# The router and the first gather of an expert layer, put in another order

## The chip, the cores and the metric

One core of a Trainium2 chip runs the whole program. The metric is the device time of one execution in microseconds (us), lower is better; it is given as the median of several runs. TensorE is called PE here, VectorE DVE, ScalarE ACT, GpSimd POOL, and SP is the engine whose queue issues the DMAs.

## The reference

The program is a two-layer backbone over 256 latent tokens with a prefix of 256 context tokens, 1024 wide, in float32. Layer 0 mixes tokens with a state-space scan and has a dense SwiGLU; layer 1 has windowed attention and, as channel mixer, the top-2-of-8 experts that this case is about. The layer's second half, for the latent tokens alone:

```python
h = modulate(rmsnorm(x, w), shift, scale)
def moe_swiglu(h, router, w1, w3, w2):
    logits = (t @ router).astype(F32)
    top_v, top_i = lax.top_k(logits, TOP_K)
    gates = jax.nn.softmax(top_v, axis=-1)
    ...
    for e in range(N_EXPERTS):
        out = out + combine[:, e:e + 1] * swiglu(t, w1[e], w3[e], w2[e])
x = x + gate * moe_swiglu(h, ...)
```

The eight experts have a hidden width of 3584; a final RMSNorm follows.

## The kernel before

The program is written engine by engine: each has one list of instructions that it works through in order, with semaphores between the lists. Nothing is scheduled by a compiler, so the order in the source is the order of execution. Activations lie transposed, 8 tiles of 128 features by tokens (`xT` the residual stream, `hT` the normalised input).

Every float32 weight or input that is multiplied at full rate is split into an upper half in the `fp32r` type, copied by ACT, and the remainder, subtracted by DVE; PE multiplies three times (upper by upper, lower by upper, upper by lower). The expert weights come as 336 units of 1 MB, in a fixed order, into ten buffers `w_raw`. SP issues units 0 to 3 early, units 4 to 9 when PE has used all dense weights, and each further one when PE has finished a unit (`w_used`). ACT's `high(n)` (L1601) makes `w_hi`, six buffers; DVE's `low(n)` (L2204) makes `w_lo` in place of `w_raw`.

The stretch that is changed lies between attention and experts. In order of the data:

- PE multiplies the attention output by four units of the output projection (`wo`, L665 to L667). DVE adds bias, gate and residual, two tiles per unit (L2194, L2198). ACT squares each tile (L1248), PE sums the squares (L621), ACT takes the root (L1254), DVE the reciprocal (L1703), PE spreads it over the partitions (L630), DVE multiplies (L1710) and ACT shifts and scales (L1265).
- PE makes the router's logits, eight matmuls with an output of 8 rows, one per tile (L1057). DVE copies them, PE transposes them to tokens by experts (L1071), DVE finds the two largest and the one-hot rows (L2216 to L2229), PE counts ranks with five small matmuls (L1077 to L1081), DVE makes the slot of each token (L2235 to L2237).
- PE also transposes the normalised input to token rows, four banks (`to_rows`, L1064), which ACT and DVE split (`h2_hi` L1669, `h2_lo` L2233; the profile drops the number and calls them h_hi and h_lo).
- PE spreads the channel mixer's gate over the partitions (L1084), ACT copies it to `gate_row` (L1672). PE transposes the residual to token rows (`residual`, L1190) and DVE copies it to the accumulator `macc` (L2309).
- DVE makes 0/1 masks `G_r` (L2260). PE gathers the tokens of experts 0 and 1 with them, 32 matmuls into four banks (`gather`, L1101). ACT and DVE split the gathered input (`x_high` L1607, `x_low` L2265), and `hidden` (L1118 to L1120) begins, 12 matmuls per weight unit.

Three waits order the end of that list in PE's program: ahead of the gate row for all four row splits, in `gather(0)` for the gate row's copy, and in `hidden` for all four banks of the lower input halves:

```python
pe.wait_ge(S["h2_low"], 4)
...
pe.wait_ge(S["h2_sb"], 5)
...
pe.wait_ge(S["xlo_done"], 4 * (E // 2) + 4)
```

On ACT the first two `high` come behind the norm, and on DVE the first two `low` come behind the masks.

## Time and profile before

| what | value |
|---|---|
| three runs | 2160.79, 2162.73, 2167.47 us (median 2162.73) |
| profiled execution: span from first to last instruction | 2161.0 us |
| PE busy | 2083.3 us, 96% |
| DVE, ACT busy | 1495.3 us (69%), 1209.1 us (56%) |
| moved by DMA | 510.06 MB, 236 GB/s on average |
| weight unit of an expert, issue to landing | 4.8 us (median of 336) |

For the profiled execution no other time than its span is known; it lies 1.73 us below the median. The profile has a page with shares of the span, and from the trace behind it views of a stretch: the chain of waits (the chain of work that ended last, with what released each step), busy time by window with the granted clock of PE (1.00 is 2.4 GHz), and the instructions of one engine in order of time. Line numbers (L1057) are those of the kernel before.

### The profile page before, as it was taken

What the parts mean: (1) busy time and instruction counts of PE and PEld (TensorE: products, weight loads), DVE (VectorE), ACT (ScalarE), POOL (GpSimd) and SP (SyncE); (2) the same over time, 40 slices, a digit from 0 to 9 for tenths busy, and PEclk for the clock granted to TensorE, in tenths of its full rate; (3) what the DMA queues carried; (4) which work ended last, traced back from release to release, by engine and by line L of the source; (5) the groups of instructions that cost most, each with busy time, mean ns of one, the idle gap of its engine ahead of it and who ended that gap; (6) DMA issues with size and microseconds to landing.
All of it is one profiled execution on the core that took longest, in us unless ns stands there. A gap on an engine that the chain in (4) does not pass through costs nothing.

```text
span 2161.0 us, 26609 instructions
## 1 busy us (share of the span) xinstructions
PE 2083.3 (96%) x11126; PEld 1674.4 (77%) x11126; DVE 1495.3 (69%) x1437; ACT 1209.1 (56%) x1258; POOL 64.0 (3%) x20
## 2 busy tenths in 40 slices
PE   7999999899899999989988999999999999999997
PEld 4788888777677777868677888888888888888885
DVE  3788888853423333225658879888888988888896
ACT  4656656632422222224656677667667676677764
POOL 0111122100000000000000000000000000000000
PEclk9999999999999999999999999999999999999998
DMA  8234444522244444222235999899999999899992
GB/s 320 100 145 179 181 161 165 185 78 98 100 179 170 156 162 174 98 103 100 98 127 217 367 367 351 335 358 360 368 350 343 352 361 353 340 366 347 368 358 101
DMA packets 71776, 510.06 MB, mean 236 GB/s; under 512 B 7969, under 2 KB 8353, under 8 KB 10977
## 3 DMA queue, kind: packets, MB, share of 16 engines
q1 hardware_dynamic: 71568, 508.15, 62.1%
q8 instruction: 90, 1.47, 0.3%
q14 instruction: 38, 0.30, 0.0%
q10 hardware_dynamic: 80, 0.13, 0.0%
HBM read 504.97 MB, written 3.28 MB: 235 GB/s over the span
## 4 chain that ended last, share of the span: by engine, by line
PE 83%; DVE 9%; ACT 3%; issue 2%; DMA 2%; SPq 0%; DVEq 0%; ACTq 0%
PE ps L1120 15%; PE ps L1118 15%; PE ps L1119 14%; PE ps L665 10%; PE ps L667 10%; PE ps L666 10%; DMA d_raw<-in_dense 1%; DVE area L1870 1%; PE ps L784 1%; PE ps L1150 1%; PE ps L677 1%; DVE area L1921 1%; DVE d_lo L1728 1%; PE ps L1181 1%; PE ps L1101 1%
## 5 line engine op out<-in xcount | busy, mean ns | idle before, releaser
L2204 DVE TENSOR_TENSOR w_lo<-w_raw,w_hi 128x2048 fp32r<-128x2048 f32 x336 | 748.4, 2287 | 46.5 <-ACT w_hi L1601 46.5
L1601 ACT ACTIVATE w_hi<-w_raw 128x2048 fp32r<-128x2048 f32 x336 | 624.8, 1917 | 72.0 <-PE ps L1120 70.7
L1728 DVE TENSOR_TENSOR d_lo<-d_raw,d_hi 128x2048 fp32r<-128x2048 f32 (+1 forms) x76 | 171.8, 2261 | 295.8 <-ACT d_hi L1301 295.8
L1118 PE MATMUL ps<-w_hi,x_hi 128*128 128x512 f32 x896 | 357.7, 399 | 3.3 <-DVE x_lo L2265 3.3
L1120 PE MATMUL ps<-w_hi,x_lo 128*128 128x512 f32 x896 | 355.8, 397 | 0.0
L1119 PE MATMUL ps<-w_lo,x_hi 128*128 128x512 f32 x896 | 351.1, 392 | 0.0
L1301 ACT ACTIVATE d_hi<-d_raw 128x2048 fp32r<-128x2048 f32 (+1 forms) x76 | 143.8, 1893 | 363.5 <-DMA d_raw<-in_dense 225.8
L665 PE MATMUL ps<-h_top,d_hi 128*128 128x512 f32 (+1 forms) x816 | 326.4, 400 | 16.3 <-DVE h_low L1720 10.6
L667 PE MATMUL ps<-h_top,d_lo 128*128 128x512 f32 (+1 forms) x816 | 319.0, 391 | 0.0
L666 PE MATMUL ps<-h_low,d_hi 128*128 128x512 f32 (+1 forms) x816 | 314.5, 385 | 0.0
L665 PEld LDWEIGHTS ps<-h_top,d_hi 128*128 128x128 f32 x816 | 155.4, 190 | 59.6 <-issue 22.4
L1120 PEld LDWEIGHTS ps<-w_hi,x_lo 128*128 128x128 f32 x896 | 168.2, 188 | 41.6
L1119 PEld LDWEIGHTS ps<-w_lo,x_hi 128*128 128x128 f32 x896 | 168.9, 189 | 40.4
L1118 PEld LDWEIGHTS ps<-w_hi,x_hi 128*128 128x128 f32 x896 | 168.4, 188 | 40.3 <-DVE x_lo L2265 3.6
L667 PEld LDWEIGHTS ps<-h_top,d_lo 128*128 128x128 f32 x816 | 155.2, 190 | 34.5
L666 PEld LDWEIGHTS ps<-h_low,d_hi 128*128 128x128 f32 x816 | 156.0, 191 | 32.6
L1118 PE MATMUL ps<-w_hi,h_hi 128*128 128x512 f32 x448 | 177.9, 397 | 1.4 <-DVE h_lo L2281 1.4
L1120 PE MATMUL ps<-w_hi,h_lo 128*128 128x512 f32 x448 | 177.4, 396 | 0.0
L1119 PE MATMUL ps<-w_lo,h_hi 128*128 128x512 f32 x448 | 175.3, 391 | 0.0
L1120 PEld LDWEIGHTS ps<-w_hi,h_lo 128*128 128x128 f32 x448 | 83.9, 187 | 20.7
L1119 PEld LDWEIGHTS ps<-w_lo,h_hi 128*128 128x128 f32 x448 | 84.2, 188 | 20.2
L1118 PEld LDWEIGHTS ps<-w_hi,h_hi 128*128 128x128 f32 x448 | 84.0, 188 | 20.3 <-DVE h_lo L2281 1.7
(299 smaller groups left out, 2485.4 us busy)
## 6 DMA issues: line engine op xcount, KB each, us to landing
w_raw<-in_experts SPq DMA_DIRECT2D x336, 1024.0 KB, 4.8
d_raw<-in_dense SPq DMA_DIRECT2D x120, 1024.0 KB, 5.9
area<-acum_rows SPq DMA_DIRECT2D x16, 1024.0 KB, 7.6
d_raw<-in_dense SPq DMA_DIRECT2D x4, 768.0 KB, 4.5
xT<-in_xt SPq DMA_DIRECT2D x4, 512.0 KB, 6.9
gate_rows<-area SPq DMA_DIRECT2D x4, 512.0 KB, 6.8
hT<-gate_rows SPq DMA_DIRECT2D x2, 1024.0 KB, 6.2
cst<-in_consts SPq DMA_DIRECT2D x2, 512.0 KB, 12.7
```

The costliest lines, as they stand in the source:

```text
L665: mm(o, w[0], v[0], start=first, stop=False)
L666: mm(o, w[0], v[1], start=False, stop=False)
L667: return mm(o, w[1], v[0], start=False, stop=last)
L677: last = mm(ps[6][c0:c0 + 32, 0:256], csT[:, k, :], d_raw[D_SLOT[n]][:, 256 * k:256 * k + 256], start=k < 4, stop=k >= 4)
L784: last = mm(o, l, r, start=n == 0, stop=n == len(steps) - 1)
L1118: mm(o, hi, w_hi[u % HIGH][:, a:a + 512], start=first, stop=False)
L1119: mm(o, hi, w_lo[u % RAW][:, a:a + 512], start=False, stop=False)
L1120: return mm(o, lo, w_hi[u % HIGH][:, a:a + 512], start=False, stop=last)
L1301: A(d_hi[si % D_HIGH][:, 0:w], d_raw[u][:, 0:w], ACT.Copy).then_inc(S["dhi_done"], 1)
L1601: A(w_hi[n % HIGH][:], w_raw[n % RAW][:], ACT.Copy).then_inc(S["whi_done"], 1)
L1728: TT(d_lo[u][:, 0:w], d_raw[u][:, 0:w], d_hi[si % D_HIGH][:, 0:w].bitcast(F32), ALU.subtract)\
L2204: TT(w_lo[n % RAW][:], w_raw[n % RAW][:], w_hi[n % HIGH][:].bitcast(F32), ALU.subtract)\
```

## The change

- PE spreads the gate row (`gate_spread`) ahead of the third of the four `wo` units, and ACT copies it ahead of the norm.
- ACT's `high(0)` and `high(1)` stand ahead of the norm's squares, DVE's `low(0)` and `low(1)` ahead of the last two residual tiles; `high(2)` stands ahead of `x_high(0)`.
- The residual's transposes stand around the spread of the norm, their copies behind DVE's products of the norm.
- The router's weights are padded from 8 to 32 columns per tile, and tile k's logits go to rows 32 (k mod 4) and on: four groups of columns of the PE array, two tiles each. A constant matrix `fold` then adds the groups while turning the logits.
- The order of the four row pieces changes to both token blocks of features 0 to 511, then both of the rest; DVE splits the first two ahead of the slots, the other two behind the masks. Gather 0 waits for two pieces, and from tile 4 on for all.
- Each pair of tiles of the gather releases its bank; `x_high` waits by bank, and expert 0's first part waits unit by unit for `x_lo`. Gather 0 writes other banks than before.
- The constants grow: the packed vectors from 536 to 728 columns, the table by 8.

```diff
+    for e in range(8):
+        c[e::32, C_FOLD + e] = 1.0
...
-    v[:, V_RW:V_RW + 64] = i["moe_router"][0].reshape(KT, P, E_N).transpose(1, 0, 2).reshape(P, 64)
+    v[:, V_RW:V_RW + 256].reshape(P, KT, 32)[:, :, 0:E_N] = i["moe_router"][0].reshape(KT, P, E_N).transpose(1, 0, 2)
...
+        RES_BANK = (4, 5, 1, 6)
+        GATHER_BANK = ((6, 7, 4, 5), (6, 7, 1, 3))
+        ROWS_OF = ((0, 0), (1, 0), (0, 1), (1, 1))
...
+            def gate_spread():
+                pe.wait_ge(S["o_fp"], 8)
+                for k in range(KT):
+                    last = mm(ps[4 + k // 4][:, (k % 4) * P:(k % 4) * P + P],
+                              modT[:, 1, 40 + k, 1:2].to_broadcast([P, P]), ident, start=True, stop=True)
+                last.then_inc(S["h2_ps"], 1)
             for j in range(4):
                 n = D_AT[("wo", j, 0)]
                 dense_wait(n)
+                if j == 2:
+                    gate_spread()
...
+            def logits(ks):
+                for k in ks:
+                    pe.wait_ge(S["n_h"], k + 1)
+                    c0 = 32 * (k % 4)
+                    last = mm(ps[0][c0:c0 + 32, 0:NLAT], rw[:, k, :], hT[:, k, 256:512], start=k < 4, stop=k >= 4)
+                return last
+            norm_sum(3, NLAT, 256)
+            pe.wait_ge(S["h2_sb"], 1)
+            residual(0)
+            norm_spread(3, NLAT)
+            residual(1)
+            logits(range(4))
             to_rows(0)
+            to_rows(1)
+            logits(range(4, KT)).then_inc(S["lg_ps"], 1)
             pe.wait_ge(S["rt_op"], 1)
             for tt in range(2):
-                last = pe.transpose(ps[0][:, 256 + 8 * tt:264 + 8 * tt], lgt[0:8, tt * P:tt * P + P], ident[0:8, 0:8])
+                last = mm(ps[0][:, 256 + 8 * tt:264 + 8 * tt], lgt[:, tt * P:tt * P + P], fold, start=True, stop=True)
...
-                    pe.wait_ge(S["h2_sb"], 5)
+                    pe.wait_ge(S["xt_sb"], 4)
                 for k in range(KT):
+                    if E == 0:
+                        pe.wait_ge(S["h2_low"], 4 if k >= 4 else 2)
...
-                last.then_inc(S["ga_ps"], 1)
+                    if k % 2:
+                        last.then_inc(S["ga_ps"], 1)
...
+                    if s == 0 and E == 0:
+                        pe.wait_ge(S["xlo_done"], i // 2 + 1)
...
             high(0)
             high(1)
+            act.wait_ge(S["h2_ps"], 1)
+            for hf in range(2):
+                last = A(gate_row[:, 512 * hf:512 * hf + 512], ps[4 + hf][:], ACT.Copy)
+            last.then_inc(S["h2_sb"], 1)
+            A(rs[:, 0:1], eps, ACT.Sqrt)
+            norm_act(3, 1, 3, lat=True)
...
+            high(2)
             x_high(0)
-            high(2)
...
+                if k == 6:
+                    low(0)
+                    low(1)
...
             norm_dve(3, lat=True)
+            turned(0)
+            turned(1)
...
+            h2_lower(0)
+            h2_lower(1)
             dv.wait_ge(S["rk_ps"], 1)
...
             masks(0, pos)
-            low(0)
-            residual(0)
-            low(1)
-            residual(1)
+            h2_lower(2)
+            h2_lower(3)
             x_low(0)
```

The order that results, with what each row waits for, at three places. First PE's list between the spread of the norm and the gather, before and now (`area,cst` is the norm's spread, `hT,col` the logits, `cst,hT` `to_rows`, `cst,xT` the residual, `cst,modT` the gate row, `G_r` the gather):

```order
L630 MATMUL ps<-area,cst 128x128 [waits n_rinv]
...
L1057 MATMUL ps<-hT,col 8x256 [waits n_h] x8
L1064 MATMUL ps<-cst,hT 128x128 x4
L1071 MATMUL ps<-cst 128x8 [waits rt_op]
...
L1064 MATMUL ps<-cst,hT 128x128 x12
L1077 MATMUL ps<-area,cst 128x8 [waits rt_op]
...
L1084 MATMUL ps<-cst,modT 128x128 [waits h2_low]
L1084 MATMUL ps<-cst,modT 128x128 x7
L1190 MATMUL ps<-cst,xT 128x128 x8
L1101 MATMUL ps<-G_r,h_hi 128x256 [waits h2_sb,g_op]
```

```order
L1075 MATMUL ps<-cst,xT 128x128 [waits h2_sb]
...
L637 MATMUL ps<-area,cst 128x128 [waits n_rinv]
...
L1075 MATMUL ps<-cst,xT 128x128 x8
L1094 MATMUL ps<-hT,col 32x256 [waits n_h] x4
L1085 MATMUL ps<-cst,hT 128x128 x8
L1094 MATMUL ps<-hT,col 32x256 [waits n_h] x4
L1108 MATMUL ps<-cst 128x8 [waits rt_op]
...
L1085 MATMUL ps<-cst,hT 128x128 [waits xt_sb]
...
L1114 MATMUL ps<-area,cst 128x8 [waits rt_op]
...
L1132 MATMUL ps<-G_r,h_hi 128x256 [waits h2_low,xt_sb,g_op]
```

Between the ranks and the gather nothing is left, and the residual stands around the spread; the gate row's eight matmuls are further up, ahead of a `wo` unit.

Second ACT's list around the norm, before and now (`xT` the squares, `hT` shift and scale, `w_hi` the weight splits):

```order
L1301 ACTIVATE d_hi_78<-d_raw_69 128x2048 [waits d_used,d_in2]
L1594 ACT_TABLE_LOAD
L1248 ACTIVATE area<-xT 128x256 [waits xres] x8
...
L1265 ACTIVATE hT<-hT,modT,alpha 128x256 [waits n_mul,alpha_done] x8
L1601 ACTIVATE w_hi_116<-w_raw_96 128x2048 [waits unit_in0]
L1601 ACTIVATE w_hi_117<-w_raw_97 128x2048 [waits unit_in1]
```

```order
L1320 ACTIVATE d_hi_78<-d_raw_69 128x2048 [waits d_used,d_in2]
L1618 ACTIVATE w_hi_116<-w_raw_96 128x2048 [waits unit_in0]
L1618 ACTIVATE w_hi_117<-w_raw_97 128x2048 [waits unit_in1]
L1685 ACTIVATE gate_row<-ps 128x512 [waits h2_ps]
...
L1687 ACT_TABLE_LOAD
L1267 ACTIVATE area<-xT 128x256 [waits xres] x8
```

The two weight splits and the copy of the gate row now stand ahead of the table load and the squares.

Third DVE's list at the last residual tiles, before and now (`ps,col,modT` and `xT` are bias and gate, then the sum; `w_lo` the weight splits):

```order
L2198 TENSOR_TENSOR xT<-xT,area 128x256 [waits at_y]
L2194 TENSOR_SCALAR area<-ps,col,modT 128x256 [waits xres,d_used]
...
L1703 RECIPROCAL area<-area 64x128 [waits n_rs]
L1710 TENSOR_TENSOR hT<-xT,ps 128x256 [waits n_bc]
...
L2216 COPY cst<-ps 8x256 [waits lg_ps]
```

```order
L2225 TENSOR_TENSOR xT<-xT,area 128x256 [waits at_y]
L2208 TENSOR_TENSOR w_lo_106<-w_raw_96,w_hi_116 128x2048 [waits whi_done]
L2208 TENSOR_TENSOR w_lo_107<-w_raw_97,w_hi_117 128x2048 [waits whi_done]
L2221 TENSOR_SCALAR area<-ps,col,modT 128x256 [waits xres,d_used]
...
L1729 TENSOR_TENSOR hT<-xT,ps 128x256 [waits n_bc]
...
L2233 COPY xT<-ps 128x2x256 [waits xt_ps] x4
L2248 COPY cst<-ps 128x256 [waits lg_ps]
```

Two splits stand in front of the last two tiles, and four copies of the residual between the norm's products and the copy of the logits.

## Rows read from the trace of the kernel before

**Rows 1.** Busy time by window, experts' stretch: PE, PEld, DVE, ACT, POOL, PEclk, DMA share, GB/s.

```profile
1153.00:2140.00 987.00, 983.58 (x4421) 798.73 (x4419) 854.15 (x525) 688.20 (x488) 0.00 (x0) 1.00 0.91 347
```

**Rows 2.** Chain of waits, logits to first expert: start us, us, engine, output, line, count.

```profile
1122.83 6.36 PE ps L1057 x16
...
1132.54 2.50 DVE h_lo L2233 x4
...
1135.08 3.68 PE ps L1084 x16
...
1138.78 1.09 ACT gate_row L1672 x2
...
1140.01 4.00 PE ps L1101 x32
...
1145.77 2.40 DVE x_lo L2265 x4
...
1148.22 0.51 PE ps L1118
```

**Rows 3.** Busy time by window, four stretches of the router and the first experts.

```profile
1122.00:1128.00 6.00, 5.17 (x13) 1.65 (x14) 2.40 (x8) 5.82 (x10) 0.00 (x0) 0.50 1.01 429
1134.50:1138.30 3.80, 3.23 (x15) 3.23 (x16) 3.70 (x9) 0.00 (x0) 0.00 (x0) 0.60 0.03 9
1148.20:1152.20 4.00, 3.98 (x11) 3.11 (x12) 3.72 (x11) 3.99 (x5) 0.00 (x0) 0.59 0.00 0
1152.20:1172.00 19.80, 19.80 (x87) 15.95 (x85) 15.66 (x8) 11.45 (x7) 0.00 (x0) 1.00 0.88 334
```

**Rows 4.** PE in order of time, second to third `wo` unit: start us, us, instruction.

```profile
1104.58 0.28 PE L667 MATMUL ps<-o_top,d_lo 128*128 128x256 f32 x1
1104.98 0.36 PE L665 MATMUL ps<-o_top,d_hi 128*128 128x256 f32 x1
```

**Rows 5.** ACT in order of time, norm to split of the gathered input [idle before <-releaser].

```profile
1106.89 1.28 ACT L1594 ACT_TABLE_LOAD   x1
...
1122.18 4.04 ACT L1265 ACTIVATE hT<-hT,modT,alpha 128x256 f32<-128x256 f32 x8 [2.30 <-DVE hT L1710]
1126.12 3.69 ACT L1601 ACTIVATE w_hi<-w_raw 128x2048 fp32r<-128x2048 f32 x2
...
1144.05 2.07 ACT L1607 ACTIVATE x_hi<-ps 128x512 fp32r<-128x512 f32 x4 [4.18 <-PE ps L1101]
```

**Rows 6.** DVE in order of time, last residual tiles to weight splits.

```profile
1116.64 0.54 DVE L2194 TENSOR_SCALAR area<-ps,col,modT 128x256 f32<-128x256 f32 x1 [3.76 <-PE ps L667]
...
1121.66 2.74 DVE L1710 TENSOR_TENSOR hT<-xT,ps 128x256 f32<-128x256 f32 x8 [0.80 <-PE ps L630]
1129.23 0.41 DVE L2216 COPY cst<-ps 8x256 f32<-8x256 f32 x1 [4.83 <-PE ps L1057]
...
1135.55 0.88 DVE L2260 TENSOR_SCALAR G_r<-cst,area 128x128 fp32r<-128x128 f32 x4
...
1139.23 1.29 DVE L2309 COPY xT<-ps 128x512 f32<-128x512 f32 x2 [0.61 <-PE ps L1190]
...
1153.30 15.51 DVE L2204 TENSOR_TENSOR w_lo<-w_raw,w_hi 128x2048 fp32r<-128x2048 f32 x7 [0.95 <-ACT w_hi L1601]
```

**Rows 7.** PE in order of time, layer 0: matmuls in four column groups behind full-width ones.

```profile
566.96 0.40 PE L667 MATMUL ps<-h_top,d_lo 128*128 128x512 f32 x1
567.28 1.07 PE L677 MATMUL ps<-d_raw,csT 128*32 128x256 f32 x16
```

**Rows 8.** PE in order of time, first and last of the five rank matmuls.

```profile
1132.56 0.39 PE L1077 MATMUL ps<-area,cst 128*128 128x8 f32 x2 [1.10 <-DVE area L2229]
...
1133.47 0.37 PE L1081 MATMUL ps<-area,cst 128*128 128x8 f32 x2
```

**Rows 9.** Busy time by window, start of the program.

```profile
5.00:30.00 25.00, 17.41 (x153) 9.11 (x154) 8.33 (x12) 12.22 (x18) 0.00 (x0) 1.00 1.01 412
```

**Rows 10.** SP in order of time, the first four weight units of the experts.

```profile
1029.38 2.09 SPq L585 DMA_DIRECT2D w_raw<-in_experts  x4
```

More of the change, by code:

```diff
@@ L484, in backbone @@
         iota8 = cst[:, C_IOTA8:C_IOTA8 + 8]
+        fold = cst[:, C_FOLD:C_FOLD + 8]
         def vc(row, n=1):
@@ L1051, in _, with residual @@
                 last.then_inc(S["d_used"], 1)
-            norm_sum(3, NLAT, 256)
-            norm_spread(3, NLAT)
-            for k in range(KT):
-                pe.wait_ge(S["n_h"], k + 1)
-                last = mm(ps[0][0:8, 0:NLAT], rw[:, k, :], hT[:, k, 256:512], start=k == 0, stop=k == KT - 1)
-            last.then_inc(S["lg_ps"], 1)
+            def residual(tt):
+                for hf in range(2):
+                    bank = RES_BANK[2 * tt + hf]
+                    for q in range(4):
+                        last = pe.transpose(ps[bank][:, q * P:q * P + P],
+                                            xT[:, 4 * hf + q, 256 + tt * P:256 + tt * P + P], ident)
+                    last.then_inc(S["xt_ps"], 1)
             def to_rows(n):
-                tt, hf = n // 2, n % 2
+                tt, hf = ROWS_OF[n]
+                if n >= 2:
+                    pe.wait_ge(S["xt_sb"], n - 1)
                 for q in range(4):
@@ L1081, in _ @@
             mm(ps[1][:, 16:24], ones, sel[:, 1, :], start=False, stop=True).then_inc(S["rk_ps"], 1)
-            pe.wait_ge(S["h2_low"], 4)
-            for k in range(KT):
-                last = mm(ps[2 + k // 4][:, (k % 4) * P:(k % 4) * P + P], modT[:, 1, 40 + k, 1:2].to_broadcast([P, P]), ident,
-                          start=True, stop=True)
-            last.then_inc(S["h2_ps"], 1)
-            GATHER_BANK = (6, 7, 1, 3)
             def gather(E):
@@ L1183, in scatter @@
                 last.then_inc(S["sc_ps"], 1)
-            def residual(tt):
-                for hf in range(2):
-                    bank = 2 * hf if tt else 4 + hf
-                    for q in range(4):
-                        last = pe.transpose(ps[bank][:, q * P:q * P + P],
-                                            xT[:, 4 * hf + q, 256 + tt * P:256 + tt * P + P], ident)
-                    last.then_inc(S["xt_ps"], 1)
             def experts(ps_):
-                if ps_ == 0:
-                    residual(0)
                 gather(E_N * ps_)
-                if ps_ == 0:
-                    residual(1)
                 for e in range(E_N):
@@ L2186, in _, with low @@
             o_lower(7)
+            def low(n):
+                dv.wait_ge(S["whi_done"], n + 1)
+                TT(w_lo[n % RAW][:], w_raw[n % RAW][:], w_hi[n % HIGH][:].bitcast(F32), ALU.subtract)\
+                    .then_inc(S["wlo_done"], 1)
             dense_low(W0 + 50)
@@ L2199, in _, with turned @@
             norm_dve(3, lat=True)
-            def low(n):
-                dv.wait_ge(S["whi_done"], n + 1)
-                TT(w_lo[n % RAW][:], w_raw[n % RAW][:], w_hi[n % HIGH][:].bitcast(F32), ALU.subtract)\
-                    .then_inc(S["wlo_done"], 1)
+            def turned(tt):
+                for hf in range(2):
+                    j = 2 * tt + hf
+                    dv.wait_ge(S["xt_ps"], j + 1)
+                    dv.tensor_copy(macc[:, 2 * j:2 * j + 2, :], ps[RES_BANK[j]][:].rearrange("p (a t) -> p a t", a=2))\
+                        .then_inc(S["xt_sb"], 1)
+            turned(0)
+            turned(1)
             r = 0
```

57 lines of the change are left out of this document (22 added, 35 removed).

## The prediction

> **What bounds the kernel now.** I looked first at the stage that takes almost half of the time, the eight experts. The window over it [rows 1] shows TensorE (PE) busy 983.58 of 987.00 us at a granted clock of 1.00. The stage has no slack to give and nothing in it to hide behind: if its first matmul starts some us earlier, the end comes as many us earlier. The 16 DMA engines are at 0.91 there, but PE's first finished weight unit is what releases their stream, so it moves along with PE.
>
> So the question is when that first matmul starts, and the chain of waits just ahead of it [rows 2] answers it. The reader is to see that hardly anything in it is long, and that work stands in line which needn't: 6.36 us of logits, then 2.50 us in which DVE splits the four pieces of the normalised rows, then 3.68 us in which PE spreads the gate row, 1.09 us in which ACT copies it, 4.00 us of gather, and after it 2.40 us in which DVE makes the lower halves of the gathered input. The first expert matmul runs at 1148.22.
>
> Last I read PE's clock by stretch [rows 3]. It was granted 0.50 while the logits ran, 0.60 while the gate row was spread, and 0.59 in the first 4 us of the experts (half speed, 1.2 GHz, for most or all of each); in the experts behind that it is 1.00. Each of the three low stretches came after one in which PE mostly stood: waits between norm sums, ten tiny rank matmuls, the wait for the split input.
>
> **The change part by part.** I follow the same chain and add up how much later (+) or earlier (-) each point comes.
>
> *Gate row among the last projections.* Sixteen passes of 128 columns now stand ahead of the third output projection. At half clock they took 3.68, or 0.23 each [rows 2]; here PE is in full stride. The nearest full-clock row is the gather, 32 passes in 4.00, or 0.12 from start to start: 16 x 0.12 = 1.92. PE stood 0.28 there anyway, between the end of the last pass's turn (1104.58 + 0.12) and 1104.98 [rows 4]. **+1.64**; ends 1.5 and 3.4, and I take the full clock.
>
> *First two weight splits ahead of the norm.* On ACT the two upper halves are 3.69 [rows 5] and the gate row's copy 1.09. They start where the table load stood, at 1106.89 [rows 5], so with that load behind them they end at 1112.95, and the first four squares, due before, follow at once. I cost them at nothing: the squares they must not delay are the last two, whose input came at 1116.64 [rows 6] and later, and that gap is the cover. If it went, every us would go on the path, for all squares queue behind. On DVE the two lower halves are 2 x 2.21 = 4.42 (seven took 15.51 [rows 6]); they fill a pause of 3.76 [rows 6] whose two ends both move by the gate row's time, so the rest goes on the path. **+0.66**. Through residual, squares, root, reciprocal and spread, the last tile of the shifted input comes at 1122.18 + 4.04 = 1126.22 [rows 5], plus 2.30: 1128.52.
>
> *Logits in four column groups.* From that last tile to DVE's copy of the logits at 1129.23 [rows 6] it took 3.01 before. PE now has two short passes left: 16 such passes in four groups took 1.07 [rows 7]. But DVE must first copy the residual's four banks: it ends the norm's products at 1121.66 + 2.74 + 2.30 = 1126.70, and four copies at 1.29 a pair [rows 6] end at 1129.28, 0.76 behind the tile. **-2.25**. Ends: 0.5, and 1.4 with the transposes between at half clock, in place of 0.76. The residual's sixteen transposes lie under the root, the reciprocal and ACT's 0.5 us per tile.
>
> Here the trace shows that going from full-width matmuls into four groups costs 567.28 - 566.96 = 0.32 [rows 7], against 0.23 between full-width ones [rows 3], so about 0.1 per turn, which I leave out. The Trainium skill (TensorEngine Tiling (Array Packing), Key Properties) says that changing the tiling mode drains TensorE, which speaks against logits placed between transposes. The change turns four times there, two of them behind the last tile; draining a pass is, by the gather's passes (0.28 long, 0.12 apart), an estimated 0.16, so by that rule the gain would be 0.3 smaller.
>
> *Folding the groups.* Two transposes become two matmuls of two passes, 128x8 each. Two such passes take 0.22 [rows 8]. **+0.2**, at half clock +0.4.
>
> *Half of the row splits behind the masks.* Between the sum of the two one-hots and the slot positions stood four splits, 2.50 from 1132.54 on [rows 2]; now two, 1.25, while the rank matmuls end at 1133.47 + 0.37 = 1133.84 [rows 8], so those end last. Before, the positions could start at 1135.04, now 1.2 earlier, less what a semaphore takes. **-1.1**.
>
> *No gate row and no residual ahead of the gather.* The masks ended at 1135.55 + 0.88 = 1136.43 [rows 6], the gather began at 1140.01. It now begins 0.1 behind the masks; its second half needs the other two row splits, 1.25 of DVE, while its first half lasts 2.0. **-3.5**.
>
> *Input split bank by bank.* From the gather's end (1144.01) to 1148.22 went 4.2. ACT took 2.07 for four banks [rows 5], DVE 2.40. Both now run beside the gather, bank by bank, and each unit of 12 matmuls (2.73 at 87 in 19.80 [rows 3]) waits only for its own bank. ACT's third weight split, now ahead, lies in the router's idle time. **-4.1**. Late next is the wait for the first gate product at the end of expert 0's first part, which the change leaves as it is.
>
> *Bigger constants.* The first load grows by 192 columns, 98 KB, and the start runs at a DMA share of 1.01 and 412 GB/s [rows 9], with PE waiting for loads: **+0.24**. Ends 0 and 0.5.
>
> *The clock.* Without the idle time ahead of the experts the 0.59 stretch can go: 11 matmuls in 3.98, which take 2.5 at the pace behind it [rows 3], so -1.5 at best. But PE still stands around the ranks, the positions and the masks, as it did before the gate row's 0.60, and the gather now starts where that low stretch lay. A half-clock spell of the same length then sits in the gather and costs what the old one did; if it takes in part of the ranks too, 0.5 more. I take **+0.5**; ends -1.5 and +3.4 (whole gather at 0.23 in place of 0.12 per pass, 3.5, and 0.1 for each of 14 passes of ranks and fold, less the old 1.5).
>
> Sum: 1.64 + 0.66 - 2.25 + 0.2 - 1.1 - 3.5 - 4.1 + 0.24 + 0.5 = **-7.7 us**. The profiled execution's 2161.0 becomes 2153.3. The median of the runs shown stands 1.73 above that span, so the forecast is 2155.0. About 0.3%, 6.5 us, is what a measurement of this kernel can tell from no change, so faster means below 2156.2: the forecast is only just clear of it.
>
> **The rivals.**
> 1. *Half clock throughout.* PE's work in the new order is again short pieces between waits, and the low clock lasts through the gather as it did through the 6 us of logits [rows 3]. Term +3.4 in place of +0.5: 2157.9, which counts as the same. For it: each of three thin stretches was followed by a low one. Against it: residual transposes and logits fill some of the gaps.
> 2. *No low stretch at all.* -1.5 in place of +0.5: 2153.0. Against it: the idle time around the ranks stays.
> 3. *ACT is blocked by the early splits: slower.* ACT runs its queue in order, so if unit 0 or 1 hasn't landed at 1106.89, the whole norm waits. This decides if they came with the units that the last projection releases, at 1116.6 + 1.6: unit 0 then lands after 4.8 us, unit 1 some 2.5 later at 412 GB/s; a split, the copy, the table load and eight squares of at most 0.5 put the last square's end near 1133.8 in place of 1121.3, 12.5 more: 2167.5. Against it: units 0 to 3 were issued from 1029.38 to 1031.47 [rows 10], 75 us ahead.
> 4. *It doesn't do what it says.* The splits by bank don't overlap the gather, because DVE's last two row splits or ACT's third weight split stand ahead of them too long. With half of the 4.1 lost: 2157.1. Against it: both have their inputs when they come up.
>
> **How the numbers follow.** Forecast as worked out 0.55, rival 2 0.08, rival 1 0.21, rival 4 or another term mis-sized by as much 0.12, rival 3 with anything of its kind 0.04. Below 2156.2 lie nine tenths of the forecast (its own range is 2153 to 2157), rival 2, and a third of rival 4's case: 0.62. Same 0.34, slower 0.04. The range goes from rival 2 less the 1.9 by which the lowest run lies under the median, 2151.1, to rival 1 with as much above it, 2159.8.
>
> **What would show it.** Right: gather about 4 us and first expert matmul about 8 us earlier (1139.5 to 1141); the copy of the logits within 0.5 us of where it was; DVE's last two residual tiles about 2.3 later; no wait of PE between gather and expert 0; an experts' stretch as long as before. Wrong: squares that wait for ACT's splits, a gather at 0.23 per pass from end to end, a stall of PE at weight units 1 to 5, or an expert stage that is longer by what the router saved.

## The result, and the profile after

The changed kernel takes 2137.23 us (median of 4 runs, 2135.68 to 2140.66), against 2162.23 for the kernel before in the same comparison (2160.79 to 2167.47): a ratio of 0.9881, 95% interval 0.9869 to 0.9893, so 25 us faster. The forecast was 2155.0 us with a range down to 2151.1: the sign came as forecast, the size is three times as large.

First the busy time by window of the changed kernel (us of PE, PEld, DVE, ACT and POOL with their counts, PEclk, DMA share, GB/s), from the ranks to the first expert matmuls, and then 987 us of experts, to set beside [rows 1, 3]:

```profile
1130.00:1133.00 3.00, 2.30 (x10) 2.21 (x10) 1.82 (x6) 1.00 (x1) 0.00 (x0) 0.53 0.99 400
1133.00:1136.00 3.00, 1.96 (x9) 1.96 (x10) 2.15 (x7) 0.00 (x0) 0.00 (x0) 0.50 0.25 89
1136.00:1139.00 3.00, 3.00 (x23) 3.00 (x23) 1.38 (x2) 1.67 (x3) 0.00 (x0) 0.83 0.00 0
1139.00:1143.00 4.00, 4.00 (x21) 3.32 (x20) 3.60 (x4) 3.63 (x6) 0.00 (x0) 1.00 0.00 0
...
1144.00:2131.00 987.00, 979.43 (x4445) 804.95 (x4443) 860.99 (x538) 693.63 (x495) 0.00 (x0) 1.00 0.91 347
```

Two things are to be seen. The low clock moved ahead: it holds from the ranks into the gather, and the experts now begin at 1.00, where [rows 3] had 0.59. And PE gets through the same work faster: a window as long as that of [rows 1], set 9 us ahead like the first expert matmul, already takes in PE's last matmul, at 2129.14 where it was 2151.18, and so PE is idle for 7.6 us of it in place of 3.4.

The chain of waits of the changed kernel over the router (start us, us, engine, output, line), to set beside [rows 2]:

```profile
1122.40 2.10 PE ps L1094 x8
1124.49 1.02 PE ps L1085 x8
1125.52 0.96 PE ps L1094 x8
1126.50 0.44 DVE cst L2248
...
1130.16 0.59 PE ps L1114 x2
1130.75 0.43 PE ps L1115 x2
...
1132.50 0.18 DVE area L2272
...
1133.12 0.89 DVE G_r L2297 x4
...
1134.05 5.40 PE ps L1132 x32
...
1145.91 2.30 DVE w_lo L2208
1148.21 0.04 issue
1148.26 0.50 PE ps L1150
```

The gate row, its copy and the four row splits are gone from the chain, and the gather starts 0.04 behind the masks. Behind the gather the chain no longer shows its split as a wait of PE; what it shows is a new one, for DVE's lower half of weight unit 3, the fourth. PE in order of time (start us, us, line, operation, out, in, idle before) has the same two places:

```profile
1139.15 0.28 PE L1132 MATMUL ps<-G_r,h_lo 128*128 128x256 f32 x1
1139.27 0.40 PE L1150 MATMUL ps<-w_hi,x_hi 128*128 128x512 f32 x1
...
1147.30 0.39 PE L1152 MATMUL ps<-w_hi,x_lo 128*128 128x512 f32 x1
1148.26 0.50 PE L1150 MATMUL ps<-w_hi,x_hi 128*128 128x512 f32 x1 [0.57 <-DVE w_lo L2208]
```

The first expert matmul follows the gather at the pace of the passes. It comes 8.95 us earlier than at 1148.22, but 2.58 of that were there before the router began: the first `wo` matmul runs at 1090.63, before at 1093.21. From there to the first expert matmul it is 48.64 us, against 55.01, so the router itself gave 6.37. The rest lies ahead of it, the 2.58, and in the experts, 13.1 as the numbers below show. (Together these are the 22.1 us between the two profiled spans; the profiled execution of the changed kernel, 2140.66, was the slowest of its four, so the medians lie 25 apart.) The groups of PE's instructions by line in the experts (count, busy us, mean ns of one) show how, first of the kernel before, then of the changed one:

```profile
L1118 PE MATMUL ps<-w_hi,x_hi 128*128 128x512 f32 x892 | 355.3, 398 | 0.0
L1120 PE MATMUL ps<-w_hi,x_lo 128*128 128x512 f32 x892 | 353.6, 396 | 0.0
L1119 PE MATMUL ps<-w_lo,x_hi 128*128 128x512 f32 x892 | 348.9, 391 | 0.0
```

```profile
L1150 PE MATMUL ps<-w_hi,x_hi 128*128 128x512 f32 x889 | 352.3, 396 | 0.6 <-DVE w_lo L2208 0.6
L1152 PE MATMUL ps<-w_hi,x_lo 128*128 128x512 f32 x890 | 347.5, 390 | 0.0
L1151 PE MATMUL ps<-w_lo,x_hi 128*128 128x512 f32 x890 | 346.9, 390 | 0.0
```

The matmuls themselves have become shorter, 390 ns where 396 stood in the second line of each group and 1 to 2 ns in the others, in code that the change doesn't touch, and at the same granted clock of 1.00. These durations overlap, so the better measure is from the start of one expert matmul to the start of the next, without those behind a wait or at the low clock. Averaged over each of the three and added up, it is 697.8 ns before and 687.4 after; three such matmuls are called a triple below. With 1344 triples that is 1344 x 10.4 ns = 14.0 us. From the start of the first to that of the last weight matmul the stage took 997.21 us before and 984.09 after.

The change moves no operand of these matmuls in the order. But its larger constants stand in SBUF, the core's on-chip memory, between the activations (`xT`, `hT`, where the experts keep their gathered input and hidden values) and the work area, where all upper weight halves and the first four of the ten weight buffers lie; the other six are the ring at the start of the memory. So the work area starts 800 bytes further on: 768 for the router's padding, 32 for the 8 columns of `fold`.

### The profile page after: what moved, and what is told of

It reads as the page before. It is cut to its first block, busy times and chain, and to the rows that moved or that the text cites. A ratio compares the mean times of both kernels' runs of the same rounds, so it can differ in the third digit from the quotient of the medians.

```text
span 2138.9 us, 26621 instructions
## 1 busy us (share of the span) xinstructions
PE 2060.6 (96%) x11128; PEld 1674.9 (78%) x11128; DVE 1497.6 (70%) x1437; ACT 1208.8 (57%) x1258; POOL 61.6 (3%) x20
## 4 chain that ended last, share of the span: by engine, by line
PE 81%; DVE 11%; ACT 4%; issue 2%; DMA 2%; SPq 0%; DVEq 0%; ACTq 0%
PE ps L1150 14%; PE ps L1151 14%; PE ps L1152 14%; PE ps L672 10%; PE ps L674 10%; PE ps L673 9%; DVE area L1889 2%; DMA d_raw<-in_dense 1%; DVE d_lo L1747 1%; PE ps L1182 1%; PE ps L791 1%; PE ps L684 1%; DVE area L1940 1%; PE ps L1213 1%; PE ps L1132 1%
## 5 line engine op out<-in xcount | busy, mean ns | idle before, releaser
L1152 PE MATMUL ps<-w_hi,x_lo 128*128 128x512 f32 x896 | 349.8, 390 | 0.0
```

The lines of the kernel that those rows point to most:

```text
L1152: return mm(o, lo, w_hi[u % HIGH][:, a:a + 512], start=False, stop=last)
```

## The experiments

**Is it the place of the work area?** A gap of unused columns ahead of it, in the kernel before and in the changed one, tells this apart from everything else in the change. Of 800 bytes, 768 are three times 256, so a gap of 32 bytes in the kernel before puts the area where the change put it, modulo 256 (that is, up to whole steps of 256 bytes).

```diff
+        sb("gap", 8)        # b_gap8, a_gap8; 16 in b_gap16, a_gap16; 40 in b_gap40
         area = sb("area", AREA)
```

The kernel before with 32 bytes:

> The kernel before, with 8 unused words (32 bytes per partition) put ahead of the large work area, so that the area starts at a multiple of 64 bytes as it does after the change. Theory of the place (matmuls are slowed where the streamed operand starts at an odd multiple of 32 bytes): the time from start to start of the experts' three matmuls falls from 697.8 ns per triple (235 + 230 + 234) to about 687, 1344 triples, 14 us, and some 2.5 us come ahead of the router as they did after the change: about 2146, first expert matmul near 1145.7. Rival (the new order of the router and of the first splits speeds the experts, or the larger constants' place in DRAM does): 2162, triples at 697.8.

It took 2145.53 us (ratio to the kernel before 0.9912, 95% interval 0.9895 to 0.9928). Its experts took 983.1 us, with the matmuls of the changed kernel:

```profile
L1119 PE MATMUL ps<-w_hi,x_hi 128*128 128x512 f32 x885 | 350.1, 396 | 0.0
L1121 PE MATMUL ps<-w_hi,x_lo 128*128 128x512 f32 x886 | 345.6, 390 | 0.0
L1120 PE MATMUL ps<-w_lo,x_hi 128*128 128x512 f32 x886 | 345.0, 389 | 0.0
```

Nothing else differs from the kernel before, so neither the new order nor the larger load is needed for that gain. The kernel before with 64:

> The kernel before with 16 unused words (64 bytes) ahead of the area, so that it starts at an odd multiple of 32 bytes again. Theory of the place: no change, 2162 within 2 us, triples at 697.8 ns. If any shift of the area, or its distance to the other tiles, were what counts: up to 16 us faster.

2163.07 (0.9989, 0.9979 to 0.9998). The changed kernel with 32 more bytes:

> The changed kernel with 8 unused words ahead of the area, which so starts at an odd multiple of 32 bytes as in the kernel before. Theory of the place: triples back at 697.8 ns, 16 us lost: about 2153, which is what my terms for the router alone gave. Rival (order or DRAM): 2137, triples at 687.

2154.34 (0.9943, 0.9927 to 0.9960): the kernel that was forecast, at a place like that of the kernel with the gap of 64. And with 64 more:

> The changed kernel with 16 unused words (64 bytes) ahead of the area. Theory of the place with 64 bytes as the unit: 2137 within 2 us, triples at 687 ns. If a larger multiple counts (the area of the changed kernel starts at a multiple of 128 bytes, with this gap it doesn't): part of the 16 us lost.

2163.82 (0.9998, 0.9988 to 1.0008): with all its new order it is no faster than the kernel before, so the theory that a step of 64 bytes is free misses. Thus 32 bytes alone give 17 to 20 us, and 64 too many take all that the change gained.

**Which place counts?** A gap of 160 bytes puts the area at a multiple of 256 from the ring of weight buffers and from the activations.

> The kernel before with 40 unused words (160 bytes) ahead of the area. The fast places so far (the changed kernel, and the kernel before with 8 words) put the area at a multiple of 256 bytes; this one puts it at an odd multiple of 128. If a multiple of 128 bytes is what counts: 2146 like the kernel with 8 words, experts' triples at 687 ns. If it must be 256: about 2160, triples at 696 or more.

2139.88 (0.9893, 0.9877 to 0.9910): a multiple of 128 is enough for the experts, which take 983.6 us. The time is 5.7 less than with 32 bytes by the medians, but these come from two comparisons; by the ratios it is 4.1 less, and their intervals overlap. Then I moved single tensors: all three by 64 bytes together, only the activations (that is, gaps ahead of `xT` and of the area), and only the ring.

```diff
+        sb("gap_r", 16)      # b_all16, b_ring16
         ring = sb("ring", 6 * UNIT)
+        sb("gap_x", 16)      # b_x16, b_ring16
         xT = sb("xT", KT * NTOK)[:].rearrange("p (k t) -> p k t", k=KT)
...
+        sb("gap_a", 8)       # 8 in b_all16 and b_ring16, 24 in b_x16
         area = sb("area", AREA)
```

> The kernel before with 16 unused words (64 bytes) ahead of the ring, so that ring, residual, input and all that follows move by 64 bytes, and 8 ahead of the area; the distances between ring, inputs and area are those of the fast kernel with 8 words, but none starts at a multiple of 128 any more. Theory of the own place of each streamed operand: all three streams slow, triples at 698 to 705 ns, 2160 to 2170. Theory of the distance between the tiles in use at a time (area against ring and inputs): 2146, triples at 687.

2143.71 (0.9909, 0.9893 to 0.9926), the number of the theory of distances. If each tile's own place modulo 128 bytes were what counts, all three streams would have been slow.

> Only the residual stream and the normalised input are moved to an odd multiple of 64 bytes (16 words ahead of them, 24 ahead of the area, which lies at a multiple of 128). In the experts they hold the stationary operands alone (x and h halves). If the stationary operand's place counts: triples over 690 ns, up to 16 us more than with 8 words. If only the streamed operand's place counts: 2146 to 2149 (in the dense layers one stream of three lies in the input).

2160.89 (0.9986, 0.9976 to 0.9995). With the area at a multiple of 256 bytes from the ring, and only the activations 64 off a multiple of 128, next to nothing is gained, so the place of the stationary operands counts too.

> Only the ring of weight buffers is moved to an odd multiple of 64 bytes; inputs and area lie at multiples of 128. In the experts the lower halves of six units of ten are streamed from the ring. Theory of the own place: triples of those units some 4 to 9 ns longer than 687, those of the four units in the area at 687, in all 2150 to 2155. Theory of the distance: all units slow, 2160 or so.

2151.33 (0.9950, 0.9933 to 0.9967). This is the number of the theory of the own place, 2150 to 2155, and my forecast from distances, 2160, missed, because I had taken all units to be slow. By the trace the six units whose lower half lies in the ring take 693.4 ns per triple, and the four whose lower half lies in the area take 686.9; the distances of these four are those of b_gap8, where they take 687.1. So, taken tile by tile, the distances fit this run as well, and against the own place stands b_all16.

What counts by these runs is not where a tile lies but how far apart the tiles are that PE reads in the same matmuls. This table is worked out from the traces: the mean time from the start of one expert matmul to the start of the next (upper weights by upper input, lower by upper, upper by lower, and their sum, ns), beside the distances in the code:

```
kernel          area-ring  area-xT,hT    ns from start to start       experts
                bytes modulo 256       hi,hi  lo,hi  hi,lo    sum     us
before             96          96      234.0  229.7  234.1   697.8    997.2
b_gap16           160         160      231.4  232.2  232.9   696.5    996.4
a_gap8            160         160      231.4  232.2  232.9   696.5    996.0
a_gap16           192         192      234.3  236.3  230.1   700.7   1001.8
b_x16               0         192      232.9  234.1  232.0   698.9    998.8
b_ring16          192         128      229.4  231.9  229.6   690.9    988.9
b_gap8            128         128      231.7  227.9  227.7   687.3    983.1
b_all16           128         128      231.7  227.9  227.7   687.3    984.2
after             128         128      231.7  227.9  227.8   687.4    984.1
b_gap40             0           0      228.9  229.9  228.6   687.5    983.6
a_best2             0           0      229.1  229.8  228.5   687.4    981.7
a_best3             0           0      226.8  227.0  227.2   681.0    973.4
```

Up to b_gap40, kernels with the same distances agree to 0.1 ns, whatever their code ahead of the experts is. With both distances at a multiple of 128 bytes the sum is 687; with the activations 64 off it is 699; with the ring alone 64 off it lies between. (The last two kernels come further down.)

**PE's own reads, or other traffic?** Loads write the same memory at 350 GB/s here, ACT and DVE read and write it. The first pair also let PE read the upper half in place of the lower:

```diff
+                    c = slice(0, 2048 if n < RAW else 8)
-                    sp.dma_start(w_raw[u][:], experts_w[i]).then_inc(unit_in[u], 16)
+                    sp.dma_start(w_raw[u][:, c], experts_w[i][:, c]).then_inc(unit_in[u], 16)
...
+                mm(o, hi, (w_lo[u % RAW] if u < 10 else w_hi[u % HIGH])[:, a:a + 512], start=False, stop=False)
```

with the same `c` in ACT's and DVE's splits. These two kernels, and the two of the second pair below, leave out most of the weights; each ran once.

> The kernel before; from weight unit 10 on the loads, ACT's upper halves and DVE's lower halves cover only 8 of 2048 columns, and PE multiplies by the upper half a third time in place of the lower one, so the experts' outputs are left wrong in their data but PE's work and order stay. PE then is nearly alone at the memory in the experts' stretch. Theory A, PE's own reads get into each other's way at this place: the experts take 996 to 999 us as before, about 13 more than the next run. Theory B, PE's reads collide with the weights' loads and splits by ACT and DVE: both runs take the same, at or below 984 us.

> The same with the gap of 32 bytes ahead of the work area, so that its distances to the ring and to the activations are multiples of 128 bytes. Theory A: the experts take 983 to 985 us, some 13 less than the run without the gap. Theory B: the same as that run, within 1.5 us.

The experts took 1000.62 and 996.29 us. Both numbers miss both theories: the difference is 4.3, and both are slow although PE was nearly alone. The pair had changed which tile PE reads, which I should have avoided. So a second pair leaves PE's tiles as they are and puts the small loads and splits elsewhere:

```diff
+                    o, w = (w_raw[u], experts_w[i]) if n < RAW else (aside[:, 4 * u:4 * u + 4], experts_w[i][:, 0:4])
+                    sp.dma_start(o[:], w).then_inc(unit_in[u], 16)
```

> The kernel before; from weight unit 10 on each load, ACT's upper half and DVE's lower half is replaced by one of four columns at a place of its own, so the weights of the first ten units stay and the experts compute with them. PE reads the same tiles at the same places in the same order as in the kernel before. Theory A, the reads of PE's own operands get into each other's way: the experts take 996 to 999 us as before. Theory B, PE's reads collide with the loads and the splits: 984 us or less.

> The same with the gap of 32 bytes. Theory A: 982 to 985 us, 12 to 15 less than the run without it. Theory B: the same as that run within 1.5 us. Between the two, both count.

997.21 and 984.19 us: 13.0 apart, as with all the traffic. A window of each shows that the traffic was gone, DVE at 72 and 67 us of 400, the DMA engines at 0.03:

```profile
1160.00:1560.00 400.00, 398.00 (x1786) 322.98 (x1785) 72.15 (x213) 58.68 (x199) 0.00 (x0) 1.00 0.03 1
```

```profile
1160.00:1560.00 400.00, 397.99 (x1811) 327.74 (x1810) 67.27 (x217) 55.48 (x202) 0.00 (x0) 1.00 0.03 1
```

The sums from start to start are 697.8 and 687.3 ns, those of the kernels with full traffic: taking away 350 GB/s of loads, and the splits with them, changed the pace by less than 0.1 ns. So theory A holds: it is PE's own reads. The Trainium skill (SBUF — State Buffer, Terms) says that DMA and engine accesses use separate ports and cannot conflict; the trace agrees with that.

**The router's terms, one at a time**, at the changed kernel's place. The split of expert 0's input taken back to all four banks:

```diff
-                    act.wait_ge(S["ga_ps"], 2 * E + j + 1)
+                    act.wait_ge(S["ga_ps"], 2 * E + 4 if E == 0 else 2 * E + j + 1)
...
-                        pe.wait_ge(S["xlo_done"], i // 2 + 1)
+                        pe.wait_ge(S["xlo_done"], 4)
```

> The changed kernel, with the split of expert 0's input taken back to all four banks at once: ACT waits for the whole gather, and expert 0 for all four lower halves. My theory, the prediction's own term: from the gather's end to the first expert matmul it took 4.2 us before and nothing now, so the matmul comes 4.2 later; the stall of 0.6 at the fourth weight unit goes, and the experts' first 4 us run at half clock again, up to 1.5 more. So 2140.8 to 2142.3 us against 2137.2. Rival: the part by banks gained little, because PE is held by something else at that place: under 2138.5.

2144.54 us (2139.11 to 2150.58; ratio 0.9914, 0.9896 to 0.9932). The median lies above the 2140.8 to 2142.3 expected, and the runs of this kernel lie far apart, so the trace is the better measure: from the first `wo` matmul to the first expert matmul 52.22, 3.58 more than the changed kernel. PE in order of time and the clock in the two stretches:

```profile
1139.31 0.76 PE L1150 MATMUL ps<-w_hi,x_hi 128*128 128x512 f32 x1 [3.30 <-DVE x_lo L2302]
```

```profile
1136.20:1139.20 3.00, 0.00 (x0) 0.00 (x0) 2.52 (x5) 2.98 (x5) 0.00 (x0) 0.88 0.00 0
1139.30:1143.30 4.00, 3.99 (x10) 3.13 (x11) 3.72 (x11) 3.99 (x6) 0.00 (x0) 0.50 0.00 0
```

PE stands for 3.30 us and then works at half clock for the next 4, as in [rows 3]. (The whole stretch is 3.58 longer, as in this execution the gather ran at half clock throughout, 1.2 more, and the ranks at full clock, 1.0 less.) So the account of that stretch holds, but the split by banks is worth 3.3 of the 4.2 us that lay between gather and experts. The kernel before had one thing more in that gap, DVE's second pair of copies of the residual, ahead of its split of the gathered input:

```profile
1144.48 1.29 DVE L2309 COPY xT<-ps 128x512 f32<-128x512 f32 x2 [1.76 <-PE ps L1190]
```

The change moved these copies ahead of the copy of the logits, so the rest of the term probably came from there.

All logits in one group of columns:

```diff
-                    last = mm(ps[0][c0:c0 + 32, 0:NLAT], rw[:, k, :], hT[:, k, 256:512], start=k < 4, stop=k >= 4)
+                    last = mm(ps[0][0:32, 0:NLAT], rw[:, k, :], hT[:, k, 256:512], start=k == 0, stop=k == KT - 1)
...
```

DVE's copy and `fold` take 32 rows accordingly.

> The changed kernel with all logits in one group of 32 columns in place of four groups; where they stand between the transposes, the constants and the places in memory stay. The prediction's term: the groups are what brings the copy of the logits to within 0.76 us of the last input tile, so without them it lies up to 2.25 later: 2139.4 us. Rival: PE has only the last tile's two passes left when that tile comes, in one group as in four, and DVE's copies of the residual end later anyway; then the groups are worth nothing, and what gained there is the clock and the order: 2136.7 to 2137.8.

2143.00 us (0.9900, 0.9885 to 0.9914). The intervals of this ratio and of the changed kernel's overlap, so the time alone doesn't decide. In the trace the stretch from `wo` to the experts is 49.49, 0.85 longer. The chain of waits:

```profile
1125.66 1.02 PE ps L1085 x8
1126.69 1.86 PE ps L1093 x8
1128.57 0.42 DVE cst L2247
```

The last four tiles take 1.86 where four groups take 0.96 in the chain above. Both theories miss: by the trace the groups are worth 0.9, not 2.25 and not nothing.

The gate row between the ranks and the gather:

```diff
-                if j == 2:
-                    gate_spread()
...
             mm(ps[1][:, 16:24], ones, sel[:, 1, :], start=False, stop=True).then_inc(S["rk_ps"], 1)
+            gate_spread()
...
```

The passes wait there for two row splits only, the copy goes ahead of the split of the gathered input, and the gather does not wait for it.

> The changed kernel with the gate row's 16 passes taken out from among the output projections and put between the rank matmuls and the gather, with ACT's copy ahead of the split of the gathered input. By the prediction's terms taken apart (3.5 us gained ahead of the gather, 1.6 paid among the projections) it is 1.9 slower, 2139.1 us. Rival: PE stands for 1.6 us between the ranks and the gather, since it waits for DVE's masks; the passes fill that gap and cost from 0.4 (full clock) to 1.9 us (half clock) beyond it, while 1.5 is saved among the projections: 2136.0 to 2137.6, so this move gained nothing by itself.

2136.27 us (0.9875, 0.9857 to 0.9892): the rival's number. The chain of waits has

```profile
1132.16 3.61 PE ps L1052 x16
1135.78 3.92 PE ps L1130 x32
```

and from `wo` to the experts it is 47.67, 0.97 less than with the gate row among the projections. The gate row runs at half clock, but the gather behind it at full, 3.92 against 5.40. So moving it out of the router shows no gain by itself. By the chain of the kernel before [rows 2], what cost there was that it waited for all four row splits, and that the gather waited for its copy; no run puts back these two waits alone.

**A faster version.** Two tensors of 64 bytes behind the area instead of ahead of it, which puts it at distance 0, and DVE's third weight split ahead of the input split:

```diff
-        dcol = sb("dcol", 16)
-        idx = sb("idx", 16, U32)[:].rearrange("p (a e) -> p a e", a=2)
         area = sb("area", AREA)
+        dcol = sb("dcol", 16)
+        idx = sb("idx", 16, U32)[:].rearrange("p (a e) -> p a e", a=2)
...
+            low(2)
             x_low(0)
-            low(2)
```

> The changed kernel with two edits. Two small tensors of 64 bytes each are placed behind the work area in place of ahead of it, which moves the area 128 bytes down, to a multiple of 256 bytes from the ring and from the activations, as in the kernel before with a gap of 160 bytes. And DVE's third weight split stands ahead of the splits of the gathered input. The theory that distances modulo 256 count in the stages ahead of the experts: 5.6 us less, as between the gaps of 32 and of 160 bytes; the stall at the fourth weight unit goes, 0.6 less: 2130.5 to 2132 us. Rival: only the multiple of 128 counts, and the 5.6 were of another origin: 2136.6.

2134.74 us (0.9863, 0.9849 to 0.9878): 2.5 less than the changed kernel by the medians, where 5.2 to 6.7 were expected and the rival had 0.6, so it lies between the two. The stall at unit 3 is gone, and the first `wo` matmul runs at 1084.63, 6 earlier, though single executions with equal distances differ by up to 5 there. But the gather ran at half clock from end to end, 6.65 us, and gave 1.3 back. With the gate row between ranks and gather as well:

> The faster version (work area 128 bytes down, third weight split ahead) with the gate row's passes between the rank matmuls and the gather. In the run with that move alone the gather ran at full clock, 3.9 us, since PE did not stand ahead of it, and in the faster version it ran at half clock for 6.65 us. If the move ends the low clock here too, 1 to 2.5 us less than 2134.7: 2132.2 to 2133.7. Rival: the low clock only shifts to another place, and the time stays within 0.7 us of 2134.7.

2127.17 us (0.9829, 0.9812 to 0.9847), faster than both kernels and more than expected. Busy time by window, the ranks with the gate row and then the gather:

```profile
1119.40:1124.20 4.80, 4.76 (x27) 4.67 (x28) 4.64 (x12) 0.80 (x1) 0.00 (x0) 0.66 0.72 283
1124.20:1128.10 3.90, 3.90 (x34) 3.90 (x33) 3.02 (x4) 2.86 (x5) 0.00 (x0) 0.98 0.00 0
```

With no wait between them the clock is back before the gather. From `wo` to the experts it is 46.62, 3.3 less than in the version before it. As much again lies ahead of the first `wo` matmul (1081.31), where this edit changes nothing.

One pair of executions says little here: the same ten rank passes, behind the same idle time, took 2.3 us in the changed kernel and 1.3 in the run without the split by banks. But the three versions with the passes between ranks and gather (the third comes below) took 4.2 to 4.3 us from the gather's first start to its last end, and the six with the changed order and without that move 5.4 to 6.7.

**Is it single tiles?** Taken apart by where the lower half lies, b_gap40 and the version of 2127.17 have two paces: 681.6 and 681.7 ns for the six buffers in the ring, 696.2 and 695.8 for the four in the work area. Those four start 32 bytes off a multiple of 256 inside the area, in all kernels so far. The last run moves them, with scratch around them:

```diff
-        raw_at = [place_of["area"] + 4 * (15048 + UNIT * i) for i in range(1, 5)]
+        raw_at = [place_of["area"] + 4 * (15040 + UNIT * i) for i in range(1, 5)]
```

> The version of 2127.17 us with the four weight buffers of the work area, and the scratch tensors around them, moved 32 bytes down. They lay 32 bytes off a multiple of 256 from everything else that PE reads in the experts, in all kernels so far. In the version of 2127.17 the units whose buffer lies in the ring take 681.7 ns from start to start per three matmuls, those in these four buffers 695.8. The theory that the distances between the tiles count: now all units take 681 to 683, the experts 972 to 975.5 us in place of 981.7, and the time is 6 to 10 less: 2117 to 2121. Rival: the buffers in the work area are slow because they lie in the same area as the upper halves, whatever the bytes: 2125.5 to 2129.

Now both kinds of units take the same, 680.9 and 681.2 ns, and the experts 973.39 us, 8.35 less: the theory's numbers, so the place of single tiles counts, and not that of the whole area. This run moves the four buffers' own place modulo 64 bytes along with their distances, so it does not tell these two apart; that distances count rests on the shifts of 64 bytes above. Nor is the rule complete: in b_gap8, too, the four buffers lie 32 bytes off, and there both kinds of units take 687 ns.

The time is 2124.34 us (2119.06 to 2125.47; ratio 0.9810, 0.9791 to 0.9828), the fastest of all by its median, but only 2.8 below the version before it, where 6 to 10 were expected, and the intervals of the two overlap: in the profiled execution the first `wo` matmul ran at 1087.22, 5.9 later. PE reads nothing there that this edit moves, and I have no cause for it.

## Why the prediction came out where it did

**The step that failed** is "Bigger constants", +0.24 with ends 0 and 0.5, and with it "an experts' stretch as long as before". I costed the constants by the bytes that their load moves and nothing else (the 8 columns of `fold`, which turned out to decide, are not even in that count), and took the pace of the experts' matmuls as given because their code, order and clock stay. The 32 bytes of `fold` move the work area against the ring and the activations from 96 to 128 bytes modulo 256, and 32 bytes are worth 17 to 20 us by the runs with gaps. Of this 12 to 14 lie in the experts, and some 3 more ahead of the router, where single executions with equal distances differ by up to 5. The error was 17.8 us, and with 32 bytes more the changed kernel takes 2154.34, within 0.7 of the forecast: nearly the whole error is this term. That the first expert matmul came 8.95 earlier, close to the 8 of the prediction's signs, is in part luck, as 2.58 of it lies ahead of the router.

**The rest, against the first `wo` matmul of each kernel** (before to after, forecast in brackets). Third projection: 11.77 to 13.31, +1.54 (+1.64) for the gate row. Last residual tiles: +2.16 (+2.30), so the early splits cost 0.62 (+0.66), and ACT's cover held. The copy of the logits: 36.02 to 35.87, -0.15 (+0.05); the term of -2.25 was sized rightly, but put down to the wrong thing: the groups give 0.9 of it by the run without them, and what is left must come from the order with the transposes between and from the clock, 1.00 in place of 0.50; no run parts these two. From there to the ranks: +0.33 (+0.2). DVE, in order of time, shows the places:

```profile
1116.22 0.54 DVE L2221 TENSOR_SCALAR area<-ps,col,modT 128x256 f32<-128x256 f32 x1
...
1123.89 2.47 DVE L2233 COPY xT<-ps 128x512 f32<-128x512 f32 x4
1126.50 0.43 DVE L2248 COPY cst<-ps 128x256 f32<-128x256 f32 x1
```

Ranks to positions: 2.38 to 2.34, -0.04 (-1.1), a miss: the splits did leave the path, but all five pairs of rank matmuls ran at half clock, 2.3 us in place of 1.3 [rows 8]. Positions to gather: 5.07 to 1.55, -3.5 (-3.5). The gather: 5.22 to its end in place of 4.00, +1.2. Its end to the first expert matmul: 4.21 to nothing (-4.1), but 0.9 of it probably by the residual's copies and not by the split by banks, to which the term put all. These add up to the 6.37. The experts begin at full clock, -1.5, as the clock term had it; that term, with 1.0 in the ranks and 1.2 in the gather against it, is +0.7 (+0.5). Not foreseen as likely, though named as a sign of being wrong, is the stall at unit 3, 0.7: DVE's third weight split stood behind the whole input split, and the fourth behind the gates and the read of a flag too. So -7.2 in the trace against -7.9 without the constants. The runs agree: at equal distances the changed kernel is 8.7 us faster than the kernel before (2154.34 against 2163.07), and 8.3 by the medians of two comparisons (2137.23 against 2145.53), or 6.7 by their ratios.

**The rivals.** None decided. The last two squares, on which the norm waits, did not wait for the early splits (3), the bank splits overlapped the gather (4), and the low clock neither lasted through the gather (1) nor vanished (2). The first of these is the nearest miss: without the split by banks, and in the first of the faster versions, the gather did run at half clock throughout. At the turn from column groups to full width, from logits to transposes, the first two passes come after 0.31 and 0.16 us where 0.25 and 0.11 are usual, 0.1 per turn. The Trainium skill (TensorEngine Tiling (Array Packing), Key Properties) says that a change of tiling mode drains TensorE; the trace agrees.

**Open.** Why PE's reads depend on these distances is not settled: the traces show the intervals, not the memory. Nor is it known whether reads at the same time or one behind the other are what collides. Open too is whether distance 0 gains ahead of the experts: the first `wo` matmul came at 1081.3 to 1087.2 in the four kernels that have it, and at 1087.1 to 1092.5 in eight at distance 128, one execution of each.

## What to carry to other kernels

A change that adds a tensor moves every tensor behind it: cost it also by what it does to the relative places of the tiles that PE streams and loads, and keep a padding that can be set, so that order and place are timed apart. Where PE bounds a stage, read the mean of its matmuls in lines that a change does not touch, ahead of any story about the lines that it does. And work that fills PE's wait can be cheaper than its duration: here the clock was back for what followed.

## What the runs showed of the hardware

- The time for three 128x512 matmuls from start to start, at a granted clock of 1.00, went from 697.8 to 687.3 ns with nothing but 32 unused bytes put between the operands in SBUF, and lay between 681.0 and 700.7 over all the distances tried. Kernels with the same distances agreed to 0.1 or 0.2 ns, and with the loads and the splits by ACT and DVE taken away it stayed the same at both distances tried.
- The low clock came behind PE's standing, though not at a fixed place: behind 3.30 us of idle time the experts' first 4 us ran at 0.50; with the gate row's passes in a gap of 1.6 us the gather ran at 0.98, without them at 0.54 in the first of the two faster versions, and in the changed kernel its first 13 of 32 passes came 0.21 us apart, the others 0.12. Behind the same 1.64 us of idle time the ten rank passes took 2.3 us in the changed kernel and 1.3 in the run without the split by banks.
